# An expert block's gate product ahead of VectorE's third quarter, and a table asked for ahead of the routing exponential

## The edit

VectorE no longer makes the remainder of the third quarter of block b+1 ahead of the gate products of block b, but right behind them. On ScalarE an exponential of one column stands ahead of the wait for `logit_max`.

```diff
             stand(act, 3)
+            fn(sd[:, 0:1], epsc[:], ACT.Exp)
             act.wait_ge(logit_max, 1)
             fn(route[:, 0], route[:, 0], ACT.Exp).then_inc(logit_exp, 1)
...
             def rest_of_experts(b, r):
-                first, third = raw_half(dve, b, 0), raw_quarter(dve, b, 2)
+                first = raw_half(dve, b, 0)
                 dve.wait_ge(w_hi, count(b, 2, HI0 - 1))
                 v.tensor_tensor(expert_half(e_lo[r], 0), first, expert_half(e_hi[r], 0).bitcast(F32), ALU.subtract
                                 ).then_inc(w_split, 1)
+
+            def third_quarter(b, r):
+                third = raw_quarter(dve, b, 2)
                 dve.wait_ge(w_hi, count(b, 2, HI0))
                 v.tensor_tensor(expert_quarter(e_lo[r], 2), third, expert_quarter(e_hi[r], 2).bitcast(F32),
                                 ALU.subtract).then_inc(w_split, 1)
...
             rest_of_experts(0, 0)
+            third_quarter(0, 0)
...
                 v.tensor_tensor(HN[:, r, :], pb[r][:, FF:2 * FF], SIG[:, r, :], ALU.mult).then_inc(h_ready, 1)
+                if least < NB - 1:
+                    third_quarter(b + 1, 1 - r)
                 if least >= 1:
                     results(b - 1, 1 - r, least - 1)
```

## The program it belongs to

```
def routed_moe(v, w_router, b_router, w_exp_gate, w_exp_up, w_exp_down):
    probs = softmax(vf @ w_router)
    ...                                   # best group of 4 experts, top 2 in it, slots sorted by expert
    def expert_block(x_blk, e):           # 31 blocks of 128 slots
        h = silu(x_blk @ w_exp_gate[e]) * (x_blk @ w_exp_up[e])
        return h @ w_exp_down[e]
```

## Baseline

| what | value |
|---|---|
| median of three runs | 1984.59 us |
| the profiled execution, time and span | 1978.88 us, span 1977.1 us |
| TensorE busy in the span | 1698.6 us (86%) |
| VectorE busy in the span | 1219.2 us (62%) |
| expert stage, 1570 to 1915 us of the span (345.00 us): TensorE, VectorE, ScalarE, GpSimd busy | 320.77, 210.75, 165.47, 133.25 us |
| in it: mean granted clock of TensorE, DMA busy share | 0.98, 0.70 |
| a stretch of it without late weights, 1740 to 1780 us (40.00 us): TensorE busy | 39.17 us |

### One profiled run, no edit

How to read it: one execution, slowest core, us unless ns; L and a number is a source line. 1 busy time by engine, 2 the same in 40 slices (tenths; PEclk the granted TensorE clock), 3 DMA queues, 4 the chain that set the end, 5 groups by cost and what they waited for, 6 DMA issues and landing times.

```text
span 1977.1 us, 25076 instructions
## 1 busy us (share of the span) xinstructions
PE 1698.6 (86%) x8224; PEld 1316.7 (67%) x8225; DVE 1219.2 (62%) x2112; ACT 693.3 (35%) x1332; POOL 429.5 (22%) x344
## 2 busy tenths in 40 slices
PE   3887598989899887688999999999896298999985
PEld 3566477777787765466788888888783266666652
DVE  5449997988999967726322233232763755666647
ACT  1224343434444445546312111121322054545522
POOL 0000222343333300144000000000152134343432
PEclk9888799999999988899999999999998599999997
DMA  9173466778779533211212121120242379777546
GB/s 322 66 182 75 112 182 172 198 200 218 185 193 207 151 103 89 78 43 44 80 52 75 40 75 53 40 75 14 92 152 91 119 244 322 259 238 242 191 179 225
DMA packets 260748, 280.59 MB, mean 142 GB/s; under 512 B 61321, under 2 KB 212705, under 8 KB 260609
## 3 DMA queue, kind: packets, MB, share of 16 engines
q1 hardware_dynamic: 242448, 224.76, 39.7%
q0 software_dynamic: 10336, 37.55, 5.9%
q10 hardware_dynamic: 7864, 17.00, 2.3%
HBM read 266.27 MB, written 67.77 MB: 169 GB/s over the span
## 4 chain that ended last, share of the span: by engine, by line
PE 59%; DVE 21%; issue 6%; DMA 6%; ACT 4%; SPq 2%; POOL 1%; ACTq 1%; DVEq 0%; POOLq 0%
PE psS L1200 6%; PE psS L1201 6%; PE psS L1202 6%; DVE isel L1907 3%; PE psS L1338 3%; DVE top L1906 3%; PE pb L992 3%; PE pb L993 3%; PE pb L994 3%; PE psT L1140 2%; DMA oT<-in_w_exp_up 2%; DVE isel L1923 2%; PE pb L1319 2%; PE pb L1320 2%; PE pb L1321 2%
## 5 line engine op out<-in xcount | busy, mean ns | idle before, releaser
L1200 PE MATMUL psS<-uhi_r,ring_r 128*128 128x512 f32 x512 | 200.3, 391 | 2.7 <-DVE ring_r L2062 2.7
L1453 ACT ACTIVATE SR<-SR,negm 128x128 f32<-128x128 f32 (+7 forms) x192 | 108.4, 565 | 268.5 <-DVE negm L1948 264.1
L1201 PE MATMUL psS<-uT_r,ring_r 128*128 128x512 f32 x512 | 200.1, 391 | 0.0
L1202 PE MATMUL psS<-uhi_r,ring_r 128*128 128x512 f32 x512 | 199.9, 390 | 0.0
L992 PE MATMUL pb<-uhi_r,ring_r 128*128 128x512 f32 x384 | 165.3, 430 | 11.4 <-DVE ring_r L1849 11.4
L1906 DVE MAX8 top<-isel 128x8 f32<-128x384 f32 (+5 forms) x192 | 170.8, 890 | 2.5
L1907 DVE MATCH_REPLACE8 isel<-top,isel 128x384 f32<-128x384 f32 (+5 forms) x192 | 168.1, 876 | 0.0
L1572 ACT ACTIVATE SR<-psS 128x1024 f32<-128x1024 f32 x32 | 32.9, 1029 | 350.5 <-PE psS L1202 350.5
L993 PE MATMUL pb<-uT_r,ring_r 128*128 128x512 f32 x384 | 154.7, 403 | 0.0
L994 PE MATMUL pb<-uhi_r,ring_r 128*128 128x512 f32 x384 | 154.7, 403 | 0.0
L1787 POOL TENSOR_TENSOR ring_r<-oT,uT_r 128x1024 fp32r<-128x1024 f32 x31 | 99.1, 3196 | 175.9 <-ACT uT_r L1622 175.9
(11 more groups left out here) (365 smaller groups left out, 3934.8 us busy)
## 6 DMA issues: line engine op xcount, KB each, us to landing
ring<-in_w_in SPq DMA_DIRECT2D x63, 512.0 KB, 3.7
oT<-in_w_exp_gate SPq DMA_DIRECT2D x31, 1024.0 KB
oT<-in_w_exp_up SPq DMA_DIRECT2D x31, 1024.0 KB
isel<-in_w_exp_down SPq DMA_DIRECT2D x31, 1024.0 KB
block_results<-attn ACTq DMA_DIRECT2D x31, 512.0 KB, 4.9
attn_r<-qk_leading SPq DMA_DIRECT2D x52, 256.0 KB, 5.2
attn_r<-qk_remaining SPq DMA_DIRECT2D x51, 256.0 KB, 5.9
qk_leading<-oT_r SPq DMA_DIRECT2D x48, 256.0 KB, 2.9
```

What stands on the lines that cost most here:

```text
L1200: mm(o, whi, hi, start=(k == 0), stop=False)
L1201: mm(o, whi, lo, start=False, stop=False)
L1202: last = mm(o, wlo, hi, start=False, stop=(k == KT - 1))
```

## Measured

New time over old: 1.0044, so close to no change.

The changed kernel takes 1993.01 us (median of 11 runs, 1987.23 to 1997.6), the kernel before 1984.59 us (median of 11, 1978.19 to 1989.39): a ratio of 1.0044, with a 95% interval of 1.003 to 1.0059. It is slower, by 8.4 us in the medians. The profiled executions lie 14.2 us apart (1993.07 and 1978.88 us), as that of before is a quick one of its kernel.

The account below looks back on a forecast made before the run. The prediction took TensorE to bound the expert stage, held by VectorE's product. Shorter holds kept 7 us and the table load 1.3 us, together 8 us of 1984.6, so 1976.5 us, between 1970 and 1982.5.

Parts of the forecast that it names:

- TensorE bounds the stage and is held by the gate product: Expert stage: TensorE busy 320.77 of 345.00 us, idle for VectorE's product 13.0 us, its weight loads 30.4 us.
- Nothing is added or removed, the quarter only comes about 1.1 us later: VectorE's third quarter moved behind the product: same operations, 1.22 us taken out of the product's way, quarter about 1.1 us later.
- It isn't needed until k = 4 of the next turn: VectorE's third quarter, coming about 1.1 us later, is first needed at k = 4 of the next turn.
- About half of 13.5 us is given back to late weights and gathered rows, 7 us stay: 12 real holds shortened about 0.9 us (11 us), 13 short ones 0.2 us (2.5 us); about half lost, 7 us left.
- GpSimd's quarter still ends after the third quarter, so the loads aren't put off: GpSimd's fourth quarter, until 1809.87 in one turn, ends after VectorE's third, so the next weight load isn't put off.
- The table load fits into a wait, 1.3 us: Before the exponential, the 1.28 us table load fits ScalarE's 1.95 us wait for VectorE, saving 1.3 us.
- The strongest way to a slower end, 1991 us: TensorE late: product waiting for sigmoid holds third quarter past GpSimd's, 16 loads 0.5 us later each; slower by over 0.3%: 0.04.

## Looking back

### Why the prediction was wrong

The prediction was 1976.5 us, between 1970 and 1982.5, with 0.65 on faster; measured are 1993.01 us, 0.44% slower (0.3% to 0.59%).

**The main cause.** VectorE's third quarter and GpSimd's fourth quarter block each other: both subtract with two inputs in SBUF. Before the change VectorE ran its first half and its third quarter back to back, so that the third quarter was under way when GpSimd came (by 0.26 us in one turn), and GpSimd waited (its operation took 3.20 us in the mean, and the wait cost the kernel nothing). With the gate products in between, which read PSUM, GpSimd gets its turn first, and the third quarter is held until it is done: 2.20 us in place of 1.36 in the mean, 2.39 in place of 1.22 in single turns. Behind it stand VectorE's results, and ScalarE waits for these before it takes the next rows and weights: 95.6 us of such waits in place of 13.3. The ring through both engines (product, third quarter, results, next rows and weights, next first half) then sets the turn, whose mean length grew from 10.75 to 11.34 us, and the expert stage grew from 343.0 to 357.0 us. With GpSimd's operation cut to 16 columns the changed kernel ran at 0.9926 of the time before (third quarter 1.23 us, stage 335.8 us), while the same cut in the old order gave 1.0001. In that cut kernel ScalarE still waited 70.6 us for the results: the new order brings most of this wait with it, without loss there; the loss came with the longer ring.

The Trainium skill, "SBUF — State Buffer", section "Who interferes with whom", says that a VectorE instruction with two SBUF inputs contends with a GpSimd instruction that reads SBUF, and that the order of issue decides which of the two blocks. The traces agree: the third quarter took 1.22 us right behind the first half, and in the changed kernel it ended 1.07 to 1.09 us after GpSimd's end in each of the 29 turns from 1599 us on, though it had started anywhere from 0.94 to 1.74 us after GpSimd.

Point by point:

- *TensorE bounds the stage and is held by the gate product.* Right for the kernel before. With VectorE's results ahead of the third quarter, and so the product still straight behind the first half, TensorE's waits for the product fell from 13.0 to 7.5 us (12 to 7 times), and those of its weight loads from 30.4 to 15.7 us. In the kernel as changed they rose, to 17.6 and 36.2 us.
- *"Nothing is added or removed, the quarter only comes about 1.1 us later."* This is the step that failed. It took the 1.22 us of the operation for its own, though it belonged to the place behind the first half; at the new place it took 2.20 us in the mean, 0.84 us more than before. The trace of the kernel before showed the other side: GpSimd's fourth quarter took 3.18 us in one turn, where the shortest of its group took 2.34 us. Such a spread at a fixed shape was the mark of a wait: cut to 16 columns, GpSimd's operation still took 1.00 us in the old order and 0.23 us in the new.
- *It isn't needed until k = 4 of the next turn.* True for TensorE, whose waits within these matmuls were 0.2 us in all, and beside the point: the operation that suffers is the next in VectorE's queue, the results. With the results ahead of the third quarter the kernel took 0.9952 of the time before (0.9937 to 0.9968). With the order of the change and ScalarE's store one turn later it took 0.997 (0.9953 to 0.9987), with the third quarter still at 1.94 us.
- *About half of 13.5 us is given back to late weights and gathered rows, 7 us stay.* The size was of the right order for a change without the collision: with GpSimd's operation cut in both, the stage of the new order was 5.7 us shorter than that of the old one in the single profiles, and the kernel 10.7 us faster in the medians, the table's 1.3 us with it. With the results ahead of the third quarter the stage was 8.6 us shorter than before (334.4 us). How much is given back to late weights or rows was not measured by itself.
- *GpSimd's quarter still ends after the third quarter, so the loads aren't put off.* It missed: the third quarter now ends about 1.08 us after GpSimd's. SyncE's waits for it ahead of the loads went from 1.0 us in all to 13.9 us (18 times). But late weights held ScalarE less than before (2.5 against 11.9 us), so this was not the loss.
- *The table load fits into a wait, 1.3 us.* The load left the path. From the start of VectorE's last subtraction ahead of the exponential to the exponential's start it was 1.72 us before and is 0.39 us now, 1.33 us less. The table alone gave 0.9976 (0.9953 to 0.9999).
- *The strongest way to a slower end, 1991 us.* It named a product late behind its sigmoid, which holds the third quarter, and delayed loads. The third quarter did end after GpSimd's, as it said; the mechanism was another, and that its figure lies 2 us from the measured time is luck.

I had also held, after seeing the traces, that VectorE's register read ahead of the third quarter (14.2 us of idle time) was part of the loss. With the read put back in front of the first half the kernel took 1.0061 of the time before (1.0037 to 1.0086): the third quarter only waited longer, 2.71 us in the mean.

### What to carry to other kernels

The time of a VectorE operation with two SBUF inputs belongs to its place as much as to its shape: before it is moved, look at what GpSimd does at the new place, and whether GpSimd's operations of one shape show two durations, as one of them is then a wait that a new order can hand to VectorE. And ask of a moved operation not only when its own result is needed but which result stands behind it in the queue: one store that waits for that result, in front of other work of its engine, turned a delay of 1 us a turn into the bound of the stage.

### What the runs showed of the hardware

- VectorE's 128x1024 fp32 subtraction from two SBUF inputs took 1.22 us where GpSimd did not hold it. In the changed kernel, where GpSimd's had started first, it ended 1.07 to 1.09 us after GpSimd's in each of 29 turns, whenever it had started. GpSimd's of the same shape took 2.34 to 2.45 us there, and 3.20 us in the mean in the kernel before, where VectorE's was under way.
- GpSimd's subtraction of 16 columns took 0.22 us in most turns of the new order, and 1.00 us in the mean in the old order, behind VectorE's third quarter.
- The time in which one of the two engines held the other is shown as busy time of the held engine: VectorE's busy time in the span grew from 1219.2 to 1249.7 us with the same operations.
- VectorE's products with an operand in PSUM took 0.42 us in every kernel, with GpSimd's long operation under way or with that of 16 columns.
- GpSimd's copy of one column took 0.18 us free and 1.18 us behind VectorE's held operation. The gather of the rows hardly moved by it, as GpSimd's quarter ahead was shorter: it started 4.27 us after that quarter's start (1870.65 to 1874.92), in the kernel before 4.11 us (1848.54 to 1852.65).
- The read of a register ahead of an operation showed as idle time of 0.47 us in the mean (14.2 us in 30), and cost nothing where the operation behind it had to wait anyway.
